# The recurrence's level products as two 64x64 blocks on separate column halves of TensorE

## The chip, the cores and the metric

The program runs on one core of one Trainium2 chip. The metric is the device time of one execution in microseconds; the figure quoted is the median of three.

## The reference

One layer over 1024 latent tokens with 256 context tokens, width 1024: a modulated RMSNorm, one wide input projection, a gated linear recurrence in both directions over 8 heads of 128 features, a pooling mixer, a merge, and a mixture of 16 experts. The change is in the recurrence, which the reference writes in chunks:

```
def step(state, inp):
    qc, kc, vc, gc = inp
    b = jnp.cumsum(gc, axis=2)
    rel = jnp.where(causal[:, :, None], b[:, :, :, None, :] - b[:, :, None, :, :], -jnp.inf)
    scores = jnp.einsum('bhtd,bhsd,bhtsd->bhts', qc, kc, jnp.exp(rel))
    o = (jnp.einsum('bhts,bhsv->bhtv', scores, vc)
         + jnp.einsum('bhtd,bhdv->bhtv', qc * jnp.exp(b), state))
...
ox_f, _ = chunked_recurrence(qx, kxf, ix, gxf, sc_f)
ox_b, _ = chunked_recurrence(flip(qx), flip(kxb), flip(ix), flip(gxb), sc_b)
ox = ox_f + flip(ox_b)
```

So each head needs, for pairs of tokens s and t, the product of key and query weighted by the decay between them.

## The kernel before

The kernel is written engine by engine: each phase is a block in which every engine has its own instruction stream, and counted semaphores (`Steps`: a named step of a head, counted up) order them. Nothing is scheduled by a tool; the order of the code is the order on the engine.

The phase touched is `phase_heads`, a loop over the 8 heads. All operands of the recurrence are float32. A head's 1024 tokens are 8 chunks (`NC`) of 128. The 128x128 scores of a chunk are not built from exponentials of differences but by a tree of 7 levels. First `recur_diagonal` multiplies the token-by-token keys and queries (`ps_x[:, c, :]`, 8 products) and ScalarE copies all of `ps_x` to `scores` (line 937). Then for level l the tokens fall into blocks of 2^(l+1); only the pairs between the two halves of a block are new. ScalarE gathers the keys into `stage` (`gather_pairs`, line 926), TensorE makes the full 128x128 product of each chunk with `pair_ap(q2, ...)` as moving operand (`recur_level`, line 796), and VectorE writes the pairs of that level into `scores` with `copy_predicated` under a mask (line 1063), after it has multiplied keys and queries by the decay of the level (lines 1050 and 1052) and halved the table of decays (line 1059). `pair_ap` picks, for each token, the plane of `q2` that its half of the block needs; at level 0 it changes plane at every element, at level 1 at every second, and so on.

TensorE runs the input projection of the next head between the levels: `task` ("q0", "q1", "a0", ...) is 8 times `matmul3`, 24 products in a reduced-precision float32 form (fp32r) with 512 moving columns (lines 84 to 86; 256 for the context tasks). The order on TensorE in a head is: diagonal, context keys (line 771), level 0, start state (line 786), then one task and one level in turn for levels 1 to 6, then the keys, updates and the output.

Level 0 waits for ScalarE's copy of the diagonal; each later level waits for its gathered keys ("pairs") and for VectorE's masked copy of the level before ("p"), which reads `ps_x`. VectorE's work of a level waits for that level's products (semaphore step "level"). `ps_x` is one buffer, 8 chunks by 128 columns.

A matrix product in float32 shows as two loads and two products in the trace (L796 has 896 of each: 8 heads, 7 levels, 8 chunks, two); an fp32r one shows as one of each. The page writes the stationary columns after the star: 128*128 is a product with 128 columns loaded, 128x128 the moving operand.

Of the kernel before, what the change touches and what calls it, by code (L numbers as in the profile page):

```python
# [30 lines left out]
P = 128  # L31
# [7 lines left out]
NC = T // P  # L39
# [495 lines left out]
def pair_view(t, level, cols, first):  # L535


    half = 1 << level
    step = (cols if first == 0 else -cols) + half
    return [[2 * half, cols // (2 * half)], [step, 2], [1, half]], first * cols, t  # L540


def pair_ap(t, level, first, lo=0, n=T):

    dims, base, tile = pair_view(t, level, T, first)
    dims[0][1] = n // dims[0][0]
    return bass.AP(tile, base + lo, [[2 * T, P]] + dims)
# [11 lines left out]
def phase_heads(nc, dram, keep, ux_head, ux_tail):  # L559
# [15 lines left out]
    BLOCKS = [Q_OFF, FF_OFF, FB_OFF, I_OFF, OG_OFF]  # L575
    HALVES = 2 * len(BLOCKS)
    RING = 5

    LAST_USE = ["q1", "c", "c", "vc", "g1"]
    FILL = [name for name in TASKS if name not in ("c", "vc")]  # L580
# [6 lines left out]
    with ExitStack() as ctx:  # L587
        def sb(name, shape, dt=F32):
            return ctx.enter_context(nc.sbuf_tensor("h_" + name, shape, dt))

        def psum(name, shape):
            return ctx.enter_context(nc.psum_tensor("h_ps_" + name, shape, F32))

        def sem(name):
            return ctx.enter_context(nc.semaphore("h_" + name))

        w_raw = sb("w_raw", [P, RING, KT // 2, P])
        w_head = sb("w_head", [P, RING, KT // 2, P], F32R)
        w_tail = sb("w_tail", [P, RING, KT // 2, P], F32R)
        masks = sb("masks", [P, LEVELS, P], U8)  # L600

        sig = sb("sig", [P, N512])
        q_next = sb("q_next", [P, T])
# [6 lines left out]
        q2 = sb("q2", [P, 2, T])  # L610
        k2 = sb("k2", [P, 2, T])
        stage = sb("stage", [P, T])
# [3 lines left out]
        k_tok = sb("k_tok", [P, NC, P])  # L616
# [10 lines left out]
        ps_x = psum("x", [P, NC, P])  # L627
        ps_o = psum("o", [P, NC, P])
        ps_w = psum("w", [P, NC, P])

        s_raw = [sem(f"w_landed{i}") for i in range(RING)]
        s_mask = sem("masks_landed")
# [28 lines left out]
        def _(sp):  # L661
# [3 lines left out]
            def load_weights(g):  # L665
                for n in range(HALVES):
# [5 lines left out]

                    before = n - RING
                    sp.wait_ge(pool_w.sem, pool_w.after(g, f"tail{before}") if before >= 0 else pool_w.after(g - 1, f"tail{before + HALVES}"))
                    sp.dma_start(w_raw[:, n % RING], w_in[:, k0:k0 + KT // 2, bass.ds(at, P)]).then_inc(s_raw[n % RING], 16)

# [37 lines left out]
        def _(pe):  # L714
# [59 lines left out]
            def recur_diagonal(h):  # L774
                pe.wait_ge(v_p.sem, v_p.after(h, "ksum"))
                pe.wait_ge(act_v.sem, act_v.after(h, "v"))
                for c in range(NC):
                    last = pe.matmul(ps_x[:, c, :], k_tok[:, c, :], q_next[:, c * P:(c + 1) * P], start=True, stop=True)
                last.then_inc(pe_r.sem, 1)

            def recur_start_state(h):
# [7 lines left out]
            def recur_level(h, l):  # L789
                if l == 0:  # L790
                    pe.wait_ge(act_r.sem, act_r.after(h, "diag"))
                else:
                    pe.wait_ge(act_r.sem, act_r.after(h, f"pairs{l}"))
                    pe.wait_ge(v_r.sem, v_r.after(h, f"p{l - 1}"))
                for c in range(NC):
                    last = pe.matmul(ps_x[:, c, :], stage[:, c * P:(c + 1) * P], pair_ap(q2, l, 0, c * P, P), start=True, stop=True)  # L796
                last.then_inc(pe_r.sem, 1)

            def recur_keys(h, plane):
# [37 lines left out]
            def head(h, g):  # L837

                def t(name):
                    if g is not None:  # L840
                        task(g, name)
                    elif name in FILL:
                        task(NH, name, fill=True)

                recur_diagonal(h)
                recur_context_keys(h)
                recur_level(h, 0)
                recur_start_state(h)
                for l, name in enumerate(("q0", "q1", "a0", "a1", "b0", "b1"), 1):
                    t(name)  # L850
                    recur_level(h, l)
                t("c")
                recur_keys(h, 0)
                t("v0")
                recur_updates(h, 0)
                recur_keys(h, 1)
                t("v1")
                recur_updates(h, 1)
                t("vc")
                recur_output(h)  # L860
                if g is not None:
                    turn_values(g)
                t("g0")
                t("g1")
                recur_turn(h)
# [1286 lines left out]
def build(nc, dram):  # L2152

    with ExitStack() as ctx:
        def sb(stack, name, shape, dt=F32):
            return stack.enter_context(nc.sbuf_tensor(name, shape, dt))

        keep = {"cols": sb(ctx, "cols", [P, P]), "ident": sb(ctx, "ident", [P, P]),
                "scale2": sb(ctx, "scale2", [P, KT]), "shift2": sb(ctx, "shift2", [P, KT]),
                "gates": sb(ctx, "gate_rows", [P, 2, D]),  # L2160
                "csil": sb(ctx, "csil", [P, KT, 2]),
                "lb": sb(ctx, "lb", [P, 2, NH]), "olb": sb(ctx, "olb", [P, 2, NH])}
        with ExitStack() as mixer:
            ux_head = sb(mixer, "ux_head", [P, KT, TA], F32R)
            ux_tail = sb(mixer, "ux_tail", [P, KT, TA], F32R)
            phase_modulate(nc, dram, keep, ux_head, ux_tail)
            phase_pool_gates(nc, dram, keep, ux_head, ux_tail)
            phase_heads(nc, dram, keep, ux_head, ux_tail)
        probs_t = sb(ctx, "probs_t", [P, T])
        early = {"best": sb(ctx, "early_best", [NE, CAP]), "where": sb(ctx, "early_where", [NE, CAP], U32)}  # L2170
        with ExitStack() as merge:
            y = sb(merge, "y", [P, KT, T])
            weighed = sb(merge, "weighed", [P, 2, D])
            phase_merge(nc, dram, keep, y, weighed, probs_t)
            phase_project(nc, dram, keep, y, weighed, probs_t, early)
        phase_experts(nc, dram, keep, probs_t, early)
        phase_final(nc, dram)
# [30 lines left out]
```

## Time and profile before

| | us |
|---|---|
| median of three runs | 2118.12 |
| lowest, highest | 2117.78, 2121.77 |
| span of the profiled execution | 2116.1 |
| median less that span (what lies around the span) | 2.0 |
| PE busy in the span | 1856.0 |
| DVE busy in the span | 1286.3 |

The profiled execution is known by its span only; the time of an execution is the span and what lies ahead of it and behind it, here 2.0 us against the median. The phase of the heads reaches from about 326 us to 1135 us of the span. In a timeline row the first number is the start, the second the time from the start of the first to the end of the last of the instructions merged in the row, and `x16` their count. The duration of one product in the trace is longer than the distance to the next one, because products overlap in the pipeline; the distance (here called the step) is what counts on the engine. It is (time of the row less one duration) divided by (count less one).

### The profile page before, as it was taken

Reading aid. Unit: us, or ns where it says so; the run is one execution under the profiler, and the core shown is the slowest. Engines: PE = TensorE matmul, PEld = TensorE weight load, DVE = VectorE, ACT = ScalarE, POOL = GpSimd, SP = SyncE. Lnnn points to the kernel's source line nnn. Section 1 sums busy time; section 2 is a strip of 40 time slices with the busy share of each in tenths; the row PEclk is TensorE's granted clock in tenths of the full one; section 3 lists DMA queues with packets and bytes.
Section 4 is the critical chain, followed back from the end, with each engine's and each line's share of the span. In section 5 each row is a group of like instructions: output and inputs, shape, how many; then the busy total and the mean of one; then the engine's idle time right before and its main releaser. Section 6 shows DMA issues by size and latency. Waiting matters only on the chain. (4 is left out here: it accounts for less than half of the span.)

```text
span 2116.1 us, 25957 instructions
## 1 busy us (share of the span) xinstructions
PE 1856.0 (88%) x9427; PEld 1546.1 (73%) x9427; DVE 1286.3 (61%) x1397; ACT 759.4 (36%) x924; POOL 615.4 (29%) x386
## 2 busy tenths in 40 slices
PE   6689979999999999999986997980699999999992
PEld 1568767888888888888874885870587878787872
DVE  1490005464646464654553886359499999999983
ACT  2300101121322222221313002442377777777752
POOL 0344234241413224132323340005022424242423
PEclk9899989999999999999998998985799999999996
DMA  6212121010101011010105874324499999999995
GB/s 260 93 61 99 70 88 40 26 40 20 45 15 45 20 40 47 13 50 25 45 31 176 262 238 160 130 90 159 173 370 393 379 388 382 387 381 386 385 324 189
DMA packets 172922, 344.94 MB, mean 163 GB/s; under 512 B 9063, under 2 KB 99916, under 8 KB 172750
## 3 DMA queue, kind: packets, MB, share of 16 engines
q1 hardware_dynamic: 161214, 304.51, 39.4%
q0 software_dynamic: 4608, 16.78, 3.1%
q10 hardware_dynamic: 7056, 23.07, 2.9%
q8 instruction: 27, 0.44, 0.1%
q14 instruction: 17, 0.14, 0.0%
HBM read 308.68 MB, written 35.65 MB: 163 GB/s over the span
## 5 line engine op out<-in xcount | busy, mean ns | idle before, releaser
L84 PE MATMUL h_ps_z<-ux_head,h_w_head 128*128 128x512 f32 (+1 forms) x912 | 344.3, 378 | 28.1 <-POOL h_w_tail L700 28.1
L86 PE MATMUL h_ps_z<-ux_head,h_w_tail 128*128 128x512 f32 (+1 forms) x912 | 336.4, 369 | 0.0
L85 PE MATMUL h_ps_z<-ux_tail,h_w_head 128*128 128x512 f32 (+1 forms) x912 | 336.2, 369 | 0.0
L2000 DVE TENSOR_TENSOR e_w_tail<-e_w_raw,e_w_head 128x2048 fp32r<-128x2048 f32 x122 | 272.4, 2282 | 8.5 <-ACT e_w_head L1913 8.4
L1913 ACT ACTIVATE e_w_head<-e_w_raw 128x2048 fp32r<-128x2048 f32 x128 | 236.2, 1904 | 21.8 <-DMA e_w_raw<-in_w_e_gate 14.1
L698 POOL TENSOR_TENSOR h_w_head<-h_w_raw,h_zeros 128x512 fp32r<-128x512 f32 x90 | 109.9, 1221 | 403.9 <-PE h_ps_z L86 400.5
L84 PEld LDWEIGHTS h_ps_z<-ux_head,h_w_head 128*128 128x128 f32 x912 | 173.0, 190 | 57.0 <-issue 17.6
L86 PEld LDWEIGHTS h_ps_z<-ux_head,h_w_tail 128*128 128x128 f32 x912 | 172.7, 189 | 29.3
L1822 POOL TENSOR_TENSOR e_settled<-e_zero_u 128x1 uint32<-128x1 uint32 x16 | 124.1, 7756 | 233.9 <-DVE e_rows L2039 233.9
L85 PEld LDWEIGHTS h_ps_z<-ux_tail,h_w_head 128*128 128x128 f32 x912 | 173.0, 190 | 26.1
L2005 DVE TENSOR_TENSOR e_w_tail<-e_w_raw,e_w_head 128x2048 fp32r<-128x2048 f32 x64 | 143.5, 2284 | 8.1 <-ACT e_w_head L1919 8.1
L796 PEld LDWEIGHTS h_ps_x<-h_q,h_stage 128*128 128x128 f32 x896 | 113.8, 192 | 27.8 <-DVE h_scores L1063 15.5
L796 PE MATMUL h_ps_x<-h_q,h_stage 128*128 128x128 f32 x896 | 119.6, 287 | 16.6 <-DVE h_scores L1063 11.2
L926 ACT ACTIVATE h_stage<-h_k 128x1024 f32<-128x1024 f32 x56 | 64.5, 1151 | 177.5 <-DVE h_k L1050 148.8
L700 POOL TENSOR_TENSOR h_w_tail<-h_w_raw,h_w_head 128x512 fp32r<-128x512 f32 x90 | 125.5, 1394 | 7.1
L1919 ACT ACTIVATE e_w_head<-e_w_raw 128x2048 fp32r<-128x2048 f32 x64 | 118.6, 1903 | 2.1 <-DMA e_w_raw<-in_w_e_down 2.1
L1050 DVE TENSOR_TENSOR h_k<-h_k,h_tot_even 128x1024 f32<-128x1024 f32 x32 | 51.2, 1599 | 111.2 <-PE h_ps_x L796 111.2
L84 PE MATMUL e_ps_down<-e_w_head,e_h_head 128*128 128x512 f32 x256 | 103.5, 404 | 15.4 <-DVE e_w_tail L2005 15.4
L84 PE MATMUL b_ps_z<-ux_head,b_w_head 128*128 128x512 f32 x240 | 95.5, 398 | 20.9 <-POOL b_w_tail L406 14.7
L84 PE MATMUL e_ps_gate<-e_w_head,e_x_head 128*128 128x512 f32 x256 | 102.7, 401 | 8.2 <-DVE e_w_tail L2000 4.2
L86 PE MATMUL e_ps_gate<-e_w_head,e_x_tail 128*128 128x512 f32 x256 | 101.1, 395 | 0.0
L86 PE MATMUL e_ps_down<-e_w_head,e_h_tail 128*128 128x512 f32 x256 | 100.8, 394 | 0.0
(274 smaller groups left out, 3846.0 us busy)
## 6 DMA issues: line engine op xcount, KB each, us to landing
e_w_raw<-in_w_e_gate SPq DMA_DIRECT2D x64, 1024.0 KB, 9.4
e_w_raw<-in_w_e_up SPq DMA_DIRECT2D x64, 1024.0 KB, 7.0
e_w_raw<-in_w_e_down SPq DMA_DIRECT2D x64, 1024.0 KB, 6.5
h_w_raw<-in_w_in SPq DMA_DIRECT2D x90, 256.0 KB, 2.9
m_w_mod<-in_w_mod SPq DMA_DIRECT2D x16, 1024.0 KB, 5.7
wmod<-in_w_mod SPq DMA_DIRECT2D x4, 2048.0 KB, 16.2
m_gate<-scr_gates SPq DMA_DIRECT2D x16, 512.0 KB, 4.4
b_w_raw<-in_w_in SPq DMA_DIRECT2D x15, 512.0 KB, 3.9
```

The costliest lines, as they stand in the source:

```text
L84: pe.matmul(out, w[0], x[0], start=start, stop=False)
L85: pe.matmul(out, w[0], x[1], start=False, stop=False)
L86: return pe.matmul(out, w[1], x[0], start=False, stop=stop)
L698: pool.tensor_tensor(w_head[:, slot], w_raw[:, slot], zeros[:, 0:1].unsqueeze(2).broadcast_to([P, KT // 2, P]), ALU.add).then_inc(pool_w.s ...
L700: pool.tensor_tensor(w_tail[:, slot], w_raw[:, slot], w_head[:, slot].bitcast(F32), ALU.subtract).then_inc(pool_w.sem, 1)
L796: last = pe.matmul(ps_x[:, c, :], stage[:, c * P:(c + 1) * P], pair_ap(q2, l, 0, c * P, P), start=True, stop=True)
L926: act.activation(stage[:], pair_ap(k2, l, 0), ACT.Copy).then_inc(act_r.sem, 1)
L1822: pool.tensor_tensor(settled[:, 1:2], zero_u[:], zero_u[:], ALU.add).then_inc(pool_out, 1)
L1913: act.activation(w_head[:, n % SPLIT], w_raw[:, n % RAW], ACT.Copy).then_inc(act_gu.sem, 1)
L1919: act.activation(w_head[:, (2 * NCH + c) % SPLIT], w_raw[:, (2 * NCH + c) % RAW], ACT.Copy).then_inc(act_d.sem, 1)
L2000: v.tensor_tensor(w_tail[:, n % SPLIT], w_raw[:, n % RAW], w_head[:, n % SPLIT].bitcast(F32), ALU.subtract).then_inc(v_gu.sem, 1)
L2005: v.tensor_tensor(w_tail[:, (2 * NCH + c) % SPLIT], w_raw[:, (2 * NCH + c) % RAW], w_head[:, (2 * NCH + c) % SPLIT].bitcast(F32), ALU.subt ...
```

## The change

The diagonal and levels 0 to 5, in which all pairs lie inside a block of 64 tokens or fewer, are computed as two products for each chunk in place of one: the tokens 0 to 63 and the tokens 64 to 127 of the chunk. Each has 64 stationary columns, 64 moving columns and all 128 features as contraction, and writes one diagonal 64x64 block of `ps_x[:, c, :]`. The program marks them as tiles of 128 rows by 64 columns of the array, at column 0 and at column 64. Level 6 keeps the full product. The other two quarters of `ps_x` are not written; the masks of levels 0 to 5 do not select them, and level 6's mask selects all of them.

```diff
+    HALF = P // 2
...
                 for c in range(NC):
-                    last = pe.matmul(ps_x[:, c, :], k_tok[:, c, :], q_next[:, c * P:(c + 1) * P], start=True, stop=True)
+                    for lo in (0, HALF):
+                        last = pe.matmul(ps_x[lo:lo + HALF, c, lo:lo + HALF], k_tok[:, c, lo:lo + HALF],
+                                         q_next[:, c * P + lo:c * P + lo + HALF], start=True, stop=True)
                 last.then_inc(pe_r.sem, 1)
...
-                for c in range(NC):
-                    last = pe.matmul(ps_x[:, c, :], stage[:, c * P:(c + 1) * P], pair_ap(q2, l, 0, c * P, P), start=True, stop=True)
+                if 2 << l <= HALF:
+                    for c in range(NC):
+                        for lo in (0, HALF):
+                            last = pe.matmul(ps_x[lo:lo + HALF, c, lo:lo + HALF], stage[:, c * P + lo:c * P + lo + HALF],
+                                             pair_ap(q2, l, 0, c * P + lo, HALF), start=True, stop=True)
+                else:
+                    for c in range(NC):
+                        last = pe.matmul(ps_x[:, c, :], stage[:, c * P:(c + 1) * P], pair_ap(q2, l, 0, c * P, P), start=True, stop=True)
                 last.then_inc(pe_r.sem, 1)
```

On TensorE at the start of a head, before (ISA and REGISTER_ALU rows are the sequencer's own waits and sums; `x8` counts matrix products, of which each is two loads and two products in the trace):

```order
L776 REGISTER_ALU
L778 MATMUL h_ps_x<-h_q_next,h_k_tok 128x128 x8
L766 REGISTER_ALU
L767 ISA
L768 ISA
L771 MATMUL h_ps_w<-ident,h_f_next 128x128 x4
L791 ISA
L796 MATMUL h_ps_x<-h_q,h_stage 128x128 x8
L782 REGISTER_ALU
L786 MATMUL h_ps_w<-h_v_tok,h_kc_tok 128x128 x4
```

and the same place now:

```order
L777 REGISTER_ALU
L780 MATMUL h_ps_x<-h_q_next,h_k_tok 64x64 x16
L767 REGISTER_ALU
L768 ISA
L769 ISA
L772 MATMUL h_ps_w<-ident,h_f_next 128x128 x4
L794 ISA
L801 MATMUL h_ps_x<-h_q,h_stage 64x64 x16
L785 REGISTER_ALU
L789 MATMUL h_ps_w<-h_v_tok,h_kc_tok 128x128 x4
```

Nothing has moved: the diagonal and level 0 stand where they stood, with 16 products of 64x64 in place of 8 of 128x128. On TensorE at level 5, between the task "b0" and the task "b1", before:

```order
L793 REGISTER_ALU
L794 REGISTER_ALU
L796 MATMUL h_ps_x<-h_q,h_stage 128x128 x8
L740 REGISTER_ALU
L84 MATMUL h_ps_z<-ux_head,h_w_head 128x512
```

and now:

```order
L796 REGISTER_ALU
L797 REGISTER_ALU
L801 MATMUL h_ps_x<-h_q,h_stage 64x64 x16
L741 REGISTER_ALU
L84 MATMUL h_ps_z<-ux_head,h_w_head 128x512
```

The burst is still followed at once by the full-width products of the next task; level 6, one task later, still reads `L805 MATMUL h_ps_x<-h_q,h_stage 128x128 x8`. No instruction of another engine is added, removed or moved, and no wait.

## Rows read from the trace of the kernel before

**Rows 1.** The head of the page: span and instructions
```profile
span 2116.1 us, 25957 instructions
```

**Rows 2.** Window of head 1: length; PE, PEld, DVE, ACT, POOL busy; clock, DMA, GB/s
```profile
451.00:549.00 98.00, 93.83 (x566) 82.89 (x566) 52.38 (x70) 25.13 (x51) 28.48 (x22) 1.00 0.11 33
```

**Rows 3.** Waits in all heads (waited for: us, times, longest)
```profile
DVE h_k L1050 <- PE h_ps_x L796: 164.3, 56, 9.9
...
PE h_ps_x L796 <- DVE h_scores L1063: 11.2, 16, 1.1
...
PE h_ps_x L796 <- ACT h_scores L937: 5.4, 8, 0.7
```

**Rows 4.** Line 796 in all heads: min/median/max ns of one
```profile
L796 PEld LDWEIGHTS h_ps_x<-h_q,h_stage x896: 186/192/197, 353.9 to 1085.9; 128*128 128x128 f32 x180
L796 PE MATMUL h_ps_x<-h_q,h_stage x896: 272/275/423, 353.9 to 1086.0; 128*128 128x128 f32 x180
```

**Rows 5.** Timeline of PE round the level 4 products, head 0 (start, us)
```profile
386.67 0.40 PE L86 MATMUL h_ps_z<-ux_head,h_w_tail 128*128 128x512 f32 x1
386.90 1.95 PE L796 MATMUL h_ps_x<-h_q,h_stage 128*128 128x128 f32 x16
...
388.92 0.40 PE L85 MATMUL h_ps_z<-ux_tail,h_w_head 128*128 128x512 f32 x1
```

**Rows 6.** Timeline, level 1 products of head 0, loads (PEld) and products
```profile
363.59 1.98 PEld L796 LDWEIGHTS h_ps_x<-h_q,h_stage 128*128 128x128 f32 x16 [0.78 <-DVE h_scores L1063]
363.59 2.19 PE L796 MATMUL h_ps_x<-h_q,h_stage 128*128 128x128 f32 x16 [0.36 <-DVE h_scores L1063]
...
365.85 0.40 PE L85 MATMUL h_ps_z<-ux_tail,h_w_head 128*128 128x512 f32 x1
```

**Rows 7.** Timeline of PE, level 0 products of head 0 and what follows
```profile
353.94 2.92 PE L796 MATMUL h_ps_x<-h_q,h_stage 128*128 128x128 f32 x16 [0.68 <-ACT h_scores L937]
356.69 1.06 PE L786 MATMUL h_ps_w<-h_v_tok,h_kc_tok 128*128 128x128 f32 x8
```

**Rows 8.** Line 288, 2 stationary columns and 512 moving ones, all
```profile
L288 PE MATMUL ps_u<-wmod,csil x48: 592/592/1057, 14.4 to 37.6; 128*2 128x512 f32 x48
```

**Rows 9.** Timeline, the same line, products and one of its loads
```profile
31.21 2.31 PE L288 MATMUL ps_u<-wmod,csil 128*2 128x512 f32 x5
31.64 0.09 PEld L288 LDWEIGHTS ps_u<-wmod,csil 128*2 128x2 f32 x1 [0.34 <-issue]
```

**Rows 10.** Line 1474, 128 stationary columns and 1 moving: durations of one
```profile
L1474 PE MATMUL o_ps_logits<-o_ones,weighed x32: 167/250/250, 1301.3 to 1304.7; 128*128 128x1 f32 x32
```

**Rows 11.** Timeline of PE, the same line
```profile
1301.32 3.63 PE L1474 MATMUL o_ps_logits<-o_ones,weighed 128*128 128x1 f32 x32
```

**Rows 12.** Line 295, the smallest transposes: durations of one
```profile
L295 PEld LDWEIGHTS ps_col<-ident,mod_rows x16: 133/136/138, 30.9 to 53.0; 2*128 2x128 f32 x16
L295 PE MATMUL ps_col<-ident,mod_rows x16: 195/197/219, 30.9 to 53.0; 2*128 2x2 f32 x16
```

**Rows 13.** Timeline, four of these transposes in a row
```profile
38.17 0.32 PEld L295 LDWEIGHTS ps_col<-ident,mod_rows 2*128 2x128 f32 x4 [0.86 <-issue]
38.17 0.41 PE L295 MATMUL ps_col<-ident,mod_rows 2*128 2x2 f32 x4
```

**Rows 14.** Timeline, one transpose into 16 columns between full-width products
```profile
1364.25 0.39 PE L86 MATMUL o_ps_out<-o_w_head,o_y_tail 128*128 128x512 f32 x1
1364.25 0.09 PEld L1510 LDWEIGHTS o_ps_probs<-ident,o_probs 128*16 128x16 f32 x1
1364.48 0.27 PE L1510 MATMUL o_ps_probs<-ident,o_probs 128*16 128x128 f32 x1
1364.48 0.19 PEld L84 LDWEIGHTS o_ps_out<-o_w_head,o_y_head 128*128 128x128 f32 x1
...
1364.59 0.19 PEld L85 LDWEIGHTS o_ps_out<-o_w_tail,o_y_head 128*128 128x128 f32 x1
1364.82 0.39 PE L85 MATMUL o_ps_out<-o_w_tail,o_y_head 128*128 128x512 f32 x1
```

## Prediction

> **What bounds the kernel now.** I read the head of the page first: a span of 2116.1 us [rows 1], 2.0 us below the median of 2118.12. All sums below are made against this execution, and the difference found is added to the median. The change touches only TensorE's bursts of the recurrence, so the next view is the windows of the heads: a head takes 98.00 us, PE is busy for 93.83 of them at a granted clock of 1.00 of full speed (the 2.4 GHz level), VectorE for 52.38 [rows 2]. TensorE is the engine that sets the pace. The waits say how strictly: VectorE waits for the level products 56 times in 8 heads, 7 a head, 164.3 us together; the level products wait for VectorE 16 times (2 a head, levels 1 and 3) and for ScalarE 8 times (level 0), never over 1.1 us [rows 3].
>
> From this follows the price of a burst. A level's burst frees two things at its end: the next task on TensorE itself, and VectorE's work of the level, on which the next burst waits. Whichever of the two is longer, the next burst starts that much after the end of this one. So **every microsecond that a burst gains or loses is a microsecond of the head**, hidden by nothing, and the same holds for the diagonal, behind which ScalarE's copy and level 0 wait. That makes 56 changed bursts: the diagonal and levels 0 to 5 in 8 heads.
>
> **What a burst costs now.** The timeline round level 4 shows 16 products in 1.95 us [rows 5]; one lasts 275 ns [rows 4]; the step is (1.95 - 0.275) / 15 = 0.112 us, and 16 steps are 1.787 us. As a check, from the first product to the task's second one are 388.92 - 386.90 = 2.02 us, which is 16 x 0.112 and one step of a 512-column product, 0.23 (386.67 to 386.90). Level 1 starts from an idle engine: its loads come every (1.98 - 0.192) / 15 = 0.119 us, and of the 2.26 us to the task's second product 16 x 0.119 and 0.23 leave 0.13 us, about one load in the open [rows 4, 6]. Level 0, whose moving operand changes plane at every element, needs 356.69 - 353.94 = 2.75 us; less a first load of 0.11, the step is 0.165 us [rows 7].
>
> **What sets the step.** Two things could: streaming the columns, or loading them. Streaming: with 512 moving columns the step is (2.31 - 0.592) / 4 = 0.4295 us [rows 8, 9], so each column costs (0.4295 - 0.112) / 384 = 0.83 ns, and a product of 64 columns should take 0.112 - 64 x 0.83 ns = 0.059 us. Loading: with a single moving column the step is still (3.63 - 0.250) / 31 = 0.109 us [rows 10, 11], so 128 columns need about 0.11 us to load. A load of 16 columns lasts 0.09 us against 0.192 [rows 4, 14], 0.91 ns a column, so 64 columns need about 0.054 us. Both halve together, and neither falls below half.
>
> **What the change makes of it.** The products are twice as many (32 in a burst in place of 16) and each has half the columns loaded and half the columns streamed. If they run one behind the other, the work is the same, and what is new is overhead. Three things don't halve.
>
> The first is the fixed part of a step, which gives 0.059 and not 0.056. Nor does the trace of before show any pair of load and product faster than the small transposes: their loads come every (0.32 - 0.136) / 3 = 0.061 us and their products every (0.41 - 0.197) / 3 = 0.071 us [rows 12, 13]. So the bounds of the new step, run in order, are 0.059 and 0.071; I take 0.060, near the lower end, since the transposes load 128 columns each, and the loads' 0.061 is the better measure of the two (the first product's duration is modelled). The second is the way out: the 128-column load of whatever follows now stands behind a product of 0.060 and sticks out to 0.112. The third is a gain: three bursts a head start from a wait, and their first load is half as long, 0.056 us less each.
>
> For one head:
> - diagonal and levels 2 to 5, five bursts: 31 x 0.060 + 0.112 = 1.972 us against 1.787, +0.185 each, +0.93
> - level 1: 1.972 against 16 x 0.119 = 1.90, +0.07 (its penalty for the moving operand halves with the columns)
> - level 0: 31 x 0.0825 + 0.112 = 2.67 against 2.64, +0.03
> - first loads in the open: -3 x 0.056 = -0.17
>
> That is +0.86 us a head and **+6.9 us in 8 heads**: 2118.1 + 6.9 = 2125.0 us. With a step of 0.059 the same sum is 5 x 0.154 + 0.04 + 0.03 - 0.17 = +0.67 us a head, +5.4; with 0.065 it is +14.3 (1.79 a head); with 0.071, 5 x 0.526 + 0.41 + 0.03 - 0.17 = 2.90, +23.2 us. Nothing else is added: the other engines' instructions and the waits are as before, and the product after the burst is full-width as before. Level 6 is not changed.
>
> Going to a 64-column tile and back is costed at nothing. The row for that is the one transpose with 16 stationary columns between full-width products: it starts 0.23 us after the product before it, a plain step of such a product, and the second product behind it starts 1364.82 - 1364.48 = 0.34 us later, which is the transpose's own 0.11 (the two loads at 1364.48 and 1364.59) and one step of 0.23 [rows 14]. Neither the way in nor the way out shows a gap. The Trainium skill speaks against this change here: "TensorEngine Tiling (Array Packing)", Key Properties, says that a change of the tiling mode drains TensorE. By that rule this transpose should show a gap on both sides, and the trace does not agree, to 0.01 us; the rule is carried as a rival below.
>
> **Rivals.**
>
> *The two halves work at the same time.* The blocks lie on different columns, load different columns and write different partitions. If the load and the product of one half run beside those of the other, the step falls towards 0.030 and level 0's towards 0.041. Then the five bursts need 31 x 0.030 + 0.112 = 1.04 us, -0.75 each, level 1 -0.86, level 0 31 x 0.041 + 0.112 = 1.38 against 2.64, -1.26, the first loads -0.17: -6.0 us a head, -48 us, 2070 us. It decides the sign once the mean step is under 0.055, where the sum is zero (6 x 31 x step = 10.3). Against it: each half gets two products in a row (high and low part of the weights), so the overlap must reach over two loads; the loads set the pace as much as the products; and nothing in the trace of before comes faster than 0.061. If the sequencer can't feed more than half of that, the gain is about -24 us, 2094. For it: nothing in the trace excludes it, since no two neighbours there use different columns. "TensorE: Matmul & The Clock Gate", The mechanism, in the Trainium skill reports just this, products on different column tiles started some 4 ns apart and 2.38 times the speed with three of them; the trace of before has no such pair, so it can't agree or disagree.
>
> *The products of half width, in order, a little cheaper.* With a step between 0.053 and 0.058 the sum lies within 4.2 us of nothing, 0.2% of the time, which is about what a measurement of this kernel can tell from no change. That is the reading if 0.061 for the transposes is the load of 128 columns and no floor.
>
> *The change of tile drains the engine.* Then each burst pays twice what the pipeline holds: a product's 0.275 us less its step of 0.112, 0.16 us, and the load that can't be hidden, about 0.08: 0.24 x 2 x 56 = +27 us on top of the 6.9, 2152 us. Against it stands the transpose, which pays neither [rows 14]. Worse still would be a tile whose load can't run beside its own product: a step of 0.059 + 0.054 gives 32 x 0.113 = 3.6 us a burst, about +1.8 in each of 56, +100 us, 2220. Against it: in a product with only 2 stationary columns the next load starts with it, at 31.64, and the products follow every 0.4295 us all the same [rows 9].
>
> **How the numbers follow.** One behind the other: 0.54 in all, of which 0.36 with a step over 0.058 (slower by over 0.2%; its own range 2122 to 2138) and 0.18 within 0.2%. Both halves at the same time, wholly or in part: 0.38 (faster). Drained or serialised: 0.08 (slower). So faster 0.38, same 0.18, slower 0.44. The likeliest is the first, 2125. The range has to take in most of the second case, whose times go from 2070 to 2114, and the whole of the first: 2076 to 2138 leaves out the fullest overlap (0.06), steps near the upper bound and the drains (0.11).
>
> **What the profile after would show.** 32 loads and products a burst, 64 columns each, 896 more products in the diagonal and levels 0 to 5 altogether; no new wait. In a burst of level 2 to 5, a merged row of about 1.86 + 0.22 us if the forecast holds, some 0.9 + 0.22 if the halves overlap; the row of line 780 and of line 801 gives the step directly. Level 0 tells it best, since its stream is long: 2.56 us of steps in order, 1.3 overlapped, anything between if the products overlap and the loads don't. The distance from the last product of the task before to the first of the burst shows a drain: 0.23 without. The windows of the heads should be about 99 us long in place of 98. The forecast is wrong if the step leaves 0.059 to 0.065, and wrong in kind if products of the two halves start closer than the streaming of 64 columns allows.

## The result

The changed kernel takes 2088.62 us (median of 4 runs, 2087.14 to 2092.33) against 2118.66 (4 runs, 2117.78 to 2121.77; the three of before and a fourth): a ratio of 0.9855, interval 0.9841 to 0.9869, 30 us faster. The forecast was 2125.0 and slower, so its sign was wrong; the time is inside its range, in the part that was there for the rival of overlapping halves, so the range does not speak for the forecast.

The head of the page after:

```profile
span 2090.5 us, 27749 instructions
```

The span is 25.6 us shorter than in [rows 1]; this profiled execution (2092.33) is the slowest of the four. The next row is the timeline summary of the diagonal's products over all heads (duration of one, then first and last start), of before and of after:

```profile
L778 PE MATMUL h_ps_x<-h_q_next,h_k_tok x128: 272/275/275, 350.9 to 1035.4; 128*128 128x128 f32 x128
```

```profile
L780 PE MATMUL h_ps_x<-h_q_next,h_k_tok x256: 222/222/271, 352.4 to 1008.6; 128*64 128x64 f32 x128
```

Take off the length of the last burst (1.7 and 0.9 us) and divide by 7, and a head takes 97.5 us before and 93.6 after: 3.9 us a head, 31 in 8 heads. That is the difference of the medians. The two spans differ by less, because the phases behind the heads, which the change doesn't touch, took 5.8 us longer in this execution (980.8 against 975.0 us from the first product of the mixer on), and head 0 begins 1.5 us later. The runs below scatter there as widely, from 976 to 983.

A window about head 2 (the third) after, in the columns of [rows 2] (94.00 us long in place of 98.00, at the same granted clock of 1.00):

```profile
540.00:634.00 94.00, 89.61 (x698) 77.08 (x698) 53.76 (x71) 25.00 (x50) 33.62 (x22) 1.00 0.11 34
```

VectorE and GpSimd have the same work in a head as before and are busy for longer: 53.76 against 52.38 and 33.62 against 28.48. That matters below. Now the level 4 burst of head 0, PE and its loads, to be laid beside [rows 5]:

```profile
385.45 0.39 PE L86 MATMUL h_ps_z<-ux_head,h_w_tail 128*128 128x512 f32 x1
385.76 1.01 PEld L801 LDWEIGHTS h_ps_x<-h_q,h_stage 128*64 128x64 f32 x32 [0.35 <-issue]
385.77 1.15 PE L801 MATMUL h_ps_x<-h_q,h_stage 128*64 128x64 f32 x32
386.85 0.19 PEld L84 LDWEIGHTS h_ps_z<-ux_head,h_w_head 128*128 128x128 f32 x1
386.85 0.50 PE L84 MATMUL h_ps_z<-ux_head,h_w_head 128*128 128x512 f32 x1
...
387.18 0.39 PE L85 MATMUL h_ps_z<-ux_tail,h_w_head 128*128 128x512 f32 x1
```

and the durations of one, beside [rows 4]:

```profile
L801 PEld LDWEIGHTS h_ps_x<-h_q,h_stage x1536: 132/138/143, 354.7 to 1047.3; 128*64 128x64 f32 x192
L801 PE MATMUL h_ps_x<-h_q,h_stage x1536: 222/222/289, 354.7 to 1047.3; 128*64 128x64 f32 x192
```

Three things are to be seen. First, **the step**: 32 products in 1.15 us, (1.15 - 0.222) / 31 = 0.030 us each, and the loads (1.01 - 0.138) / 31 = 0.028. The forecast had 0.060 for both. Twice as many products take a little over half the time.

Second, **two gaps that were not there before**. The first product starts 385.77 - 385.45 = 0.32 us after the task's product, where a plain step is 0.23 [rows 5]: 0.09 lost. The last product starts at 385.77 + 0.93 = 386.70, and the first full-width load at 386.85, after another 0.15 us in which nothing starts. Before, from the burst's last product (386.90 + 1.95 - 0.275 = 388.58) to the task's second one were 0.34 us [rows 5]; now, from 386.70 to 387.18, they are 0.48, so 0.14 to 0.15 are lost here.

Third, the balance. From the task's last product to its second one behind the burst: 387.18 - 385.45 = 1.73 us now, 388.92 - 386.67 = 2.25 before [rows 5]. A burst that stands between two full-width stretches gained 0.52 us. Without the gaps (0.24) it would have been 0.76, as the rival had it (0.75).

How the step comes about is seen in one burst (level 4 of head 2), merged over its first three, four and six products:

```profile
572.89 0.33 PE L801 MATMUL h_ps_x<-h_q,h_stage 128*64 128x64 f32 x3
...
572.89 0.34 PE L801 MATMUL h_ps_x<-h_q,h_stage 128*64 128x64 f32 x4
...
572.89 0.39 PE L801 MATMUL h_ps_x<-h_q,h_stage 128*64 128x64 f32 x6
```

Each lasts 0.222, so the third starts 0.11 us in, the fourth 0.12 and the sixth 0.17: products start in twos, 0.01 us apart, and each two come 0.05 to 0.06 us behind the two before them, which is the forecast's step for one half. (The first two are further ahead; the duration of a burst's first product is modelled.) "TensorE: Matmul & The Clock Gate", The mechanism, in the Trainium skill describes such starts, some 4 ns apart, on tiles in different rows of the array. Here two tiles in different columns start alike, to the 0.01 us that the rows give.

Level 0 and level 1 of head 0, beside [rows 7] and [rows 6]:

```profile
354.71 1.56 PE L801 MATMUL h_ps_x<-h_q,h_stage 128*64 128x64 f32 x32 [0.54 <-ACT h_scores L946]
356.20 1.16 PE L789 MATMUL h_ps_w<-h_v_tok,h_kc_tok 128*128 128x128 f32 x8
...
363.86 1.22 PE L801 MATMUL h_ps_x<-h_q,h_stage 128*64 128x64 f32 x32 [1.03 <-DVE h_scores L1072]
```

Level 0 takes 356.20 - 354.71 = 1.49 us in this head and in every other, against 2.75: its long stream of 0.165 a step ran at (1.56 - 0.222) / 31 = 0.043. The eight start-state products behind it take 0.10 more than before (1.16 against 1.06 [rows 7]), which leaves a gain of 1.16. Level 1, from its first product to the task's second one, takes 1.49 in place of 2.26. The level products' waits for VectorE in all heads, beside [rows 3]:

```profile
PE h_ps_x L801 <- DVE h_scores L1072: 15.0, 16, 1.5
```

The level products still wait for VectorE only twice a head, but for 15.0 us in place of 11.2. And a wait is new, behind the diagonal (head 2):

```profile
539.83 1.15 PE L780 MATMUL h_ps_x<-h_q_next,h_k_tok 128*64 128x64 f32 x32
539.94 1.54 ACT L935 ACTIVATE h_stage<-h_k 128x1024 f32<-128x1024 f32 x1 [4.08 <-PE h_ps_w L843]
...
541.37 1.01 ACT L946 ACTIVATE h_scores<-h_ps_x 128x1024 f32<-128x1024 f32 x1
541.40 0.66 PE L772 MATMUL h_ps_w<-ident,h_f_next 128*128 128x128 f32 x4 [0.42 <-DVE h_out L1117]
...
542.44 1.56 PE L801 MATMUL h_ps_x<-h_q,h_stage 128*64 128x64 f32 x32 [0.38 <-ACT h_scores L946]
```

and the copy of the diagonal before (head 1):

```profile
450.50 1.02 ACT L937 ACTIVATE h_scores<-h_ps_x 128x1024 f32<-128x1024 f32 x1 [0.26 <-PE h_ps_x L778]
```

The diagonal's last product starts after 0.93 us, but the context keys behind it need a buffer that VectorE's `out` gives back, and start 1.57 us after the diagonal's first product, where before it was 1.79. They are not what level 0 waits for, though: they are done with 0.38 us to spare, and level 0 starts with the end of ScalarE's copy of the diagonal. Before, that copy waited for the diagonal; now it has to wait for ScalarE's own gather of the keys (line 935), which stands ahead of it on the engine and ends at 541.48. From the diagonal's first product to level 0's are 2.61 us now and 3.07 before (448.51 to 451.58), 0.46 won where the diagonal itself is 0.80 shorter.

**The sum for a head**, as medians over the 8 heads: levels 2, 4 and 5, 3 x -0.52 = -1.55; level 0, -1.16; level 1, -0.77, with 0.06 given back to its wait; level 3, -0.70, of which its wait takes back 0.51; the diagonal up to level 0's first product, -0.46, with 0.09 given back ahead of its first product. Together some -4.0, against the 3.9 found.

### The profile page after: what moved, and what is told of

Read it like the earlier page. It is cut to its first block and busy times, and to the rows that moved or that the text cites. A ratio compares the mean times of both kernels' runs of the same rounds, so it can differ in the third digit from the quotient of the medians.

```text
span 2090.5 us, 27749 instructions
## 1 busy us (share of the span) xinstructions
PE 1825.1 (87%) x10323; PEld 1501.9 (72%) x10323; DVE 1293.0 (62%) x1397; ACT 758.9 (36%) x924; POOL 650.3 (31%) x386
## 5 line engine op out<-in xcount | busy, mean ns | idle before, releaser
L701 POOL TENSOR_TENSOR h_w_tail<-h_w_raw,h_w_head 128x512 fp32r<-128x512 f32 x90 | 161.3, 1792 | 7.0
L1059 DVE TENSOR_TENSOR h_k<-h_k,h_tot_even 128x1024 f32<-128x1024 f32 x32 | 57.9, 1809 | 90.5 <-PE h_ps_x L801 60.7
L85 PE MATMUL e_ps_gate<-e_w_tail,e_x_head 128*128 128x512 f32 x256 | 101.2, 395 | 0.0
L85 PE MATMUL e_ps_down<-e_w_tail,e_h_head 128*128 128x512 f32 x256 | 100.7, 393 | 0.0
```

Of the source, the lines that this page charges most:

```text
L85: pe.matmul(out, w[0], x[1], start=False, stop=False)
L701: pool.tensor_tensor(w_tail[:, slot], w_raw[:, slot], w_head[:, slot].bitcast(F32), ALU.subtract).then_inc(pool_w.sem, 1)
L1059: v.tensor_tensor(pair_ap(k2, l, 0), pair_ap(k2, l, 0), total_ap(src, l, width, 0, 1, 0), ALU.mult).then_inc(v_r.sem, 1)
```

## The experiments

Each kernel was timed beside the kernel before on the same chip, and the ratio given is to that. Edits are made to the changed kernel unless said otherwise. The theory after the result: two products run at once because neighbours in the queue use different column halves; crossing between widths drains the array; and part of the gain is lost where VectorE sets the pace.

**The order of the products.** The forecast's first branch was right if this kernel keeps the old pace.

```
-for c in range(NC):
-    for lo in (0, HALF):
+for lo in (0, HALF):
+    for c in range(NC):
```

> The changed kernel with its order turned: in each burst all eight lower halves first, then all eight upper halves. Theory (the two halves load and stream at the same time, as neighbours in the stream): neighbours are now on the same columns, so the products run one behind the other at a step of 0.059 us, the merged row of a level burst lasts about 2.05 us instead of 1.15, and the time is about 2125 us. Rival (products of half the width are cheaper by themselves, wherever they lie): the row stays at 1.15 us and the time at 2089 us.

Measured: 2122.98 us (10 runs, 2120.27 to 2128.34), ratio 1.0011 (1.0001 to 1.0021). The level 4 burst:

```profile
388.25 1.90 PE L801 MATMUL h_ps_x<-h_q,h_stage 128*64 128x64 f32 x32
```

The step is (1.90 - 0.222) / 31 = 0.054 us, with the same products, loads, tiles and gaps. So the small blocks by themselves gain nothing; what gains is that a neighbour lies on the other half. It is also the kernel that the forecast described: it is 2.3 us slower than the kernel before beside it (0.2 to 4.5), where the forecast had 6.9.

**Half of the work left out.**

```
-for lo in (0, HALF):
+for lo in (0,):
```

> Leaves out the upper half (tokens 64 to 127 of each chunk) of the diagonal and of levels 0 to 5; the lower half stays. Theory of overlap: the second half costs nothing beside the first, so 16 load and product pairs on one half need as long as 32 on two: steps of 0.059 us, a row of about 1.11 us against 1.15, time 2087 to 2089 us. Rival (each pair costs 0.030 us in order): the row is 0.69 us, 0.46 less in 56 bursts, and the time about 2065 us.

Measured: 2078.17 us (4 runs), ratio 0.9801 (0.9785 to 0.9817), some 10 us under the changed kernel, with which the overlap should have made it level. The burst, though:

```profile
382.86 1.01 PEld L801 LDWEIGHTS h_ps_x<-h_q,h_stage 128*64 128x64 f32 x16 [0.35 <-issue]
382.86 1.15 PE L801 MATMUL h_ps_x<-h_q,h_stage 128*64 128x64 f32 x16
...
PE h_ps_x L801 <- DVE h_scores L1072: 7.3, 16, 1.1
```

16 products take 1.15 us, exactly as long as 32 with both halves, and so do the loads: the second half is free, which settles the overlap. Of the missing 10 us 7.7 are in the last row: the waits for VectorE are 7.3 us, not 15.0. Most of that comes ahead of level 3. At level 2 of head 2 a split of GpSimd (line 701) starts at 554.95 in this run and takes 2.38 us, and VectorE's `k` (line 1059) starts at 554.96 and takes 1.23. In the changed kernel the same two start at 559.06 and 559.08 and take 1.28 and 2.35 (their rows stand under "GpSimd later"). They start within 0.02 us of each other in both runs, and one of them takes nearly as long as both together: GpSimd's here, VectorE's there. Which of the two it is seems to hang on a hundredth of a microsecond; no run tests that by itself. It led to the experiments on GpSimd below.

**The way in and out.** One chunk of levels 1 to 5 is put back to full width, in the middle of the burst and then at its end.

```
 for c in range(NC):
+    if c == 4 and l >= 1:
+        last = pe.matmul(ps_x[:, c, :], stage[:, c * P:(c + 1) * P], pair_ap(q2, l, 0, c * P, P), start=True, stop=True)
+        continue
     for lo in (0, HALF):
```

> In levels 1 to 5 the fifth chunk is made by one full-width product, in the middle of the burst of halves: two more changes between tile widths in each of 40 bursts. Theory (a change of width drains the engine, 0.23 us for the way in and out together, read from the bursts of the changed kernel): 0.23 more for the two changes and 0.10 more for the full-width chunk, 0.33 us a burst, +13 us at most, 2095 to 2102 us, with a gap of about 0.15 us before the load of the full-width product and after it. Rival (the gaps belong to the burst's semaphore or to the task's product behind it): 0.10 us a burst, 2093 us, and no gap in the middle.

Measured: 2104.68 us (4 runs), ratio 0.9931 (0.9914 to 0.9947), some 16 us above the changed kernel, 0.40 in each of 40 bursts, a little more than the 0.33 expected, and above the 2095 to 2102 given.

```profile
385.16 0.69 PE L804 MATMUL h_ps_x<-h_q,h_stage 128*64 128x64 f32 x16
385.77 0.49 PE L801 MATMUL h_ps_x<-h_q,h_stage 128*128 128x128 f32 x2
386.19 0.57 PE L804 MATMUL h_ps_x<-h_q,h_stage 128*64 128x64 f32 x12
```

The last narrow product before the wide chunk starts (0.69 - 0.222) = 0.47 us in, at 385.63, the wide one at 385.77; then two wide products, and the narrow ones again at 386.19. With `c == NC - 1` in place of `c == 4`:

> As the run with one full-width chunk amid levels 1 to 5, but with that chunk last in the burst, so that the number of changes of width stays as in the changed kernel. Theory (a change of width costs, not the burst's end): the gap of 0.15 us stands before the full-width product inside the burst and is gone before the task behind it; the burst grows by 0.10 us only, 40 bursts, 2091 to 2093 us. Rival (the gap belongs to the end of the burst, with its semaphore): it stays before the task's load.

Measured: 2091.21 us (4 runs), ratio 0.9862 (0.9845 to 0.9878), as expected.

```profile
385.19 1.04 PE L804 MATMUL h_ps_x<-h_q,h_stage 128*64 128x64 f32 x28
386.15 0.49 PE L801 MATMUL h_ps_x<-h_q,h_stage 128*128 128x128 f32 x2
386.37 0.19 PEld L84 LDWEIGHTS h_ps_z<-ux_head,h_w_head 128*128 128x128 f32 x1
```

The gap has moved to where the width changes (narrow 385.19 + 0.82 = 386.01 to wide 386.15) and is gone ahead of the task, whose first load starts at 386.37, with the last wide product (386.15 + 0.49 - 0.275). So the gap belongs to the change of width and not to the task or to the end of a burst.

**Why [rows 14] showed no gap.** In the kernel before, line 1510, the one narrow transpose, becomes an ordinary product of the same operands.

```
-pe.transpose(ps_p[0:NE, 0:P], probs[:], ident[:]).then_inc(pe_route.sem, 1)
+pe.matmul(ps_p[0:NE, 0:P], probs[:], ident[:], start=True, stop=True).then_inc(pe_route.sem, 1)
```

> The kernel before, where the small transpose of line 1510 (16 stationary columns, between full-width products) is written as an ordinary product with the identity; it gives the same numbers and shows as two loads and two products. It tells why the row of this line showed no gap. Theory (an ordinary product in a narrow tile drains the engine on its way in and out, a transpose does not): its first load no longer starts with the product before it but some 0.3 us later, and the next full-width load 0.15 us after its last product. Rival (only tiles of two different column places drain): no gap, as with the transpose. The time stays at 2119 to 2121 us either way, 8 places.

Measured: 2123.67 us in a single run, against 2121.23 for the kernel before, which says nothing of the time. The same place:

```profile
1368.26 0.39 PE L86 MATMUL o_ps_out<-o_w_head,o_y_tail 128*128 128x512 f32 x1
...
1368.57 0.39 PE L1510 MATMUL o_ps_probs<-ident,o_probs 128*16 128x128 f32 x2
1368.89 0.19 PEld L84 LDWEIGHTS o_ps_out<-o_w_head,o_y_head 128*128 128x128 f32 x1 [0.21 <-issue]
```

Now the narrow product starts 1368.57 - 1368.26 = 0.31 us after the wide one, against 0.23 as a transpose, and the load behind it waits 0.21. The row on which the forecast put the price at nothing was of a form that doesn't pay it. Ordinary products agree with the Trainium skill's rule ("TensorEngine Tiling (Array Packing)", Key Properties) that a change of tiling mode drains the engine; this transpose didn't show it.

**GpSimd later.** The level 2 stretch of head 2 on VectorE and GpSimd, before:

```profile
566.24 1.95 PE L796 MATMUL h_ps_x<-h_q,h_stage 128*128 128x128 f32 x16
566.49 1.04 POOL L698 TENSOR_TENSOR h_w_head<-h_w_raw,h_zeros 128x512 fp32r<-128x512 f32 x1 [14.45 <-PE h_ps_z L86]
...
568.32 1.65 DVE L1050 TENSOR_TENSOR h_k<-h_k,h_tot_even 128x1024 f32<-128x1024 f32 x1 [2.45 <-PE h_ps_x L796]
...
574.68 1.49 PE L796 MATMUL h_ps_x<-h_q,h_stage 128*128 128x128 f32 x11 [1.02 <-DVE h_scores L1063]
```

and after:

```profile
557.79 1.15 PE L801 MATMUL h_ps_x<-h_q,h_stage 128*64 128x64 f32 x32
557.95 1.04 POOL L699 TENSOR_TENSOR h_w_head<-h_w_raw,h_zeros 128x512 fp32r<-128x512 f32 x1 [7.14 <-PE h_ps_z L86]
...
559.06 1.28 POOL L701 TENSOR_TENSOR h_w_tail<-h_w_raw,h_w_head 128x512 fp32r<-128x512 f32 x1
559.08 2.35 DVE L1059 TENSOR_TENSOR h_k<-h_k,h_tot_even 128x1024 f32<-128x1024 f32 x1 [1.95 <-PE h_ps_x L801]
...
566.14 1.15 PE L801 MATMUL h_ps_x<-h_q,h_stage 128*64 128x64 f32 x32 [1.53 <-DVE h_scores L1072]
```

GpSimd's splits of the task's weights start with the burst in both. The burst now ends 0.8 us sooner, so VectorE's `k` starts with GpSimd's second split (0.02 us behind it) and not 0.7 us into it, and takes 2.35 us in place of 1.65. From the start of `k` to the level 3 products are 566.14 - 559.08 = 7.06 us in place of 574.68 - 568.32 = 6.36, and those products wait 1.53 in place of 1.02. To test it, GpSimd's splits from the sixth of a head on are held until level 2's table of decays (`t2`) is halved:

```
+if n == RING:
+    pool.wait_ge(v_r.sem, v_r.after(h, "t2"))
```

> The changed kernel with one wait more on GpSimd: the sixth weight split of a head (and all behind it) starts only after VectorE's table step of level 2. Theory (VectorE's level 2 is slow, 7.0 us against 4.2 at level 1, because GpSimd's two splits run beside it): its span falls to about 4.2 us, the wait of 1.5 us before level 3 goes, level 3's VectorE work grows to 5 us and still hides: 1.5 us a head, 2077 us. Rival (level 2 is slow by its own access pattern): the span stays near 6 us and the time at 2089 us.

Measured: 2075.44 us (4 runs, 2073.92 to 2077.43), ratio 0.9788 (0.9771 to 0.9804).

```profile
553.86 1.22 DVE L1061 TENSOR_TENSOR h_k<-h_k,h_tot_even 128x1024 f32<-128x1024 f32 x1 [1.95 <-PE h_ps_x L803]
...
559.32 1.15 PE L803 MATMUL h_ps_x<-h_q,h_stage 128*64 128x64 f32 x32
...
PE h_ps_x L803 <- DVE h_scores L1074: 3.9, 8, 1.0
```

That is the 2077 expected, to 0.1%. `k` takes 1.22 us, the level 3 products no longer wait, and only level 1's 8 waits are left, 3.9 us in place of 15.0. The same wait, put into the kernel before:

> The kernel before with the same wait on GpSimd. Theory: the wait of 1.0 to 1.2 us before level 3 goes, 8 to 9 us in all, 2110 us. Rival: no change, 2119 us. If both this and the run on the changed kernel gain, the difference of their gains is what the collision took from the change, about 3 us.

Measured: 2110.05 us (4 runs), ratio 0.9946 (0.993 to 0.9963). It is worth 11.6 us there and 13.2 on top of the change (14 by the ratios). So the collision was there all along, and the change sharpened it: by the waits for VectorE by 15.0 - 11.2 = 3.8 us in all heads, by these times by 1.6 to 3, which the intervals don't tell from 3.8 or from nothing.

**Narrower still.** The diagonal and levels 0 to 4 as 32x32 blocks.

```
+side = QUARTER if 2 << l <= QUARTER else HALF
...
-for lo in (0, HALF):
+for lo in range(0, P, side):
```

> The diagonal and levels 0 to 4 as four blocks of 32x32 on four column quarters, level 5 as two halves. Theory of overlap, if four tiles work at once too: 16 groups of four, each as long as one load of 32 columns, about 0.033 us: a burst of 0.75 us as a row against 1.15, 0.4 less in 48 bursts, 2070 us, less what levels 1 and 3 lose to VectorE's waits. Rival (TensorE is fed no faster than now, 0.030 us a pair, so 64 pairs need 1.9 us): a row of 2.1 us and about 2130 us. Between them, a floor of 0.015 us a pair gives the row of now and 2089 us.

Measured: 2095.04 us (4 runs), ratio 0.9893 (0.9873 to 0.9913), slower than halves.

```profile
440.98 0.28 PE L781 MATMUL h_ps_x<-h_q_next,h_k_tok 128*32 128x32 f32 x9 [1.41 <-issue]
444.28 0.68 PE L781 MATMUL h_ps_x<-h_q_next,h_k_tok 128*32 128x32 f32 x55 [3.03 <-issue]
...
462.55 0.76 PE L803 MATMUL h_ps_x<-h_q,h_stage 128*32 128x32 f32 x64
...
PE h_ps_x L781 <- issue: 24.3, 12, 3.1
```

The burst does what it should, 64 products in 0.76 us. But at the start of the later heads TensorE stands for 4 us in two pieces, ahead of the diagonal and 9 products into it, and waits for nothing that the profile shows. This is where the program has jumped back to the head's first instruction. (The branch that closes the loop has a record of its own: 3.9 to 4.4 us long in six of its seven turns here, 0.2 in the changed kernel.) The engine also comes back slower: from 446 to 450 us its granted clock is 0.50, the 1.2 GHz level, after the stop, where the changed kernel has 1.00. Two theories: the 32-column tiles, or the length of the loop's body. Quarters in levels 0, 2 and 4 alone:

> Levels 0, 2 and 4 as four blocks of 32x32, everything else as in the changed kernel: 1.5 times the products of those three bursts, so TensorE's loop body has 192 instructions more and not 384. Theory (four tiles work at once, and the run with quarters everywhere lost its gain to a stall of 4.3 us at each jump back of the loop, which comes only with a long body): bursts of levels 0, 2, 4 shorter by 0.40 us each, the jump back at 0.2 us, 2080 us. Rival (any growth of the body stalls the jump): 4 us a head lost, 2105 us or more.

Measured: 2098.1 us (4 runs), ratio 0.9887 (0.9866 to 0.9908): the stall is there as before (`PE h_ps_x L781 <- issue`: 23.7 us), and the time lies between the theory's 2080 and the rival's 2105. Then a body as long, with no quarters: level 4's products are made four times.

```
-for c in range(NC):
+for c in [c for _ in range(4 if l == 4 else 1) for c in range(NC)]:
```

> The changed kernel with the products of level 4 made four times over into the same place (same result), all in halves: 192 instructions more in TensorE's loop body, as in the run with quarters at levels 0, 2 and 4, but no 32-column tile. Theory (length of the body alone makes the jump back stall): the jump takes about 4 us in place of 0.2, and the head's diagonal waits 3 us for instructions; with 2.9 us of added products a head, about 2088 + 23 + 25 = 2136 us. Rival (the 32-column tiles do it): the jump stays at 0.2 us and the time at 2111 us.

Measured: 2142.3 us (2 runs, 2141.39 and 2143.21), ratio 1.0098 (1.0077 to 1.0118).

```profile
PE h_ps_x L780 <- issue: 22.7, 12, 2.8
```

The stall is that of the two kernels with quarters. So no narrow tile is needed; length is enough. By the trace's records a turn of the loop has 1356 products and loads of TensorE in the changed kernel and 1420 in the one of the last experiment, which don't stall, and 1548 (this one and the one before it) and 1740 (quarters everywhere), which do.

**Level 0 alone** in halves, diagonal and levels 1 to 5 at full width (`if l == 0:`):

> Only level 0 as two halves; diagonal and levels 1 to 5 as before. Level 0 is the burst with the longest stream (moving operand in single elements). Theory: from the first product to the load behind it 1.59 us against 2.75, 1.16 less in 8 heads: 9 us, 2111 us. Rival (a shorter level 0 is eaten by VectorE's level 0 work, on which level 1 waits): 2116 us or more.

Measured: 2113.89 us (7 runs), ratio 0.9963 (0.9951 to 0.9975). The ratio makes it 7.8 us for 8 bursts, 5.3 to 10.4; the 1.16 us by which the burst is shorter would make 9.3, which is inside. Level 0 is some quarter of the change's gain.

**Quarters at level 0, splits later.** The body stays under the length that stalls.

```
+side = P // 4 if l == 0 else HALF
```

> The changed kernel with GpSimd's later splits, and level 0 as four blocks of 32x32: 64 instructions more in TensorE's loop body. Theory (the jump back stalls only from some length between this and 192 more): 0.4 us less at level 0 in 8 heads, 2072 us against 2075.4. If the limit lies lower: a stall of about 4 us a head and 2095 us.

Measured: 2075.21 us (4 runs), ratio 0.9779 (0.9762 to 0.9795), no gain over the kernel with later splits alone.

```profile
538.44 3.11 DVE L1062 TENSOR_TENSOR h_k<-h_k,h_tot_even 128x1024 f32<-128x1024 f32 x1 [1.23 <-PE h_ps_x L804]
539.53 6.32 POOL L701 TENSOR_TENSOR h_w_tail<-h_w_raw,h_w_head 128x512 fp32r<-128x512 f32 x1
...
PE h_ps_x L804 <- DVE h_scores L1075: 7.9, 8, 1.1
```

The 3 us that were expected of it didn't come. There was no stall, but level 1's waits went from 3.9 to 7.9 us: VectorE's level 0 work now sets the pace, beside a split of GpSimd, and `k` takes 3.11 us where with later splits alone it takes 2.44 at this place (1.22 undisturbed). The gain of the shorter burst is lost behind it.

## Why the prediction was wrong

- **The engine that bounds.** Right: all of the difference is in TensorE's bursts, at an unchanged granted clock.
- **The failed step is "What the change makes of it": "If they run one behind the other".** The two halves don't. The mean step is 0.030 us and not 0.060 [rows 5], and it is so for products and for loads. The order by half, where neighbours share a half, brought back 0.054 and 2123 us. What misled was the argument against the rival: that nothing in the trace comes faster than 0.061. No row of before had neighbours on different columns, so those rows bounded one tile's pace and not two tiles'. It was lack of evidence counted as evidence, and the rival was given 0.38 where the break-even at a step of 0.055 left it almost any overlap to win by.
- **The in-order sum** had the sign for the kernel that it describes, but not the size: +6.9 us forecast, +2.3 (0.2 to 4.5) measured in the order by half. That 2123.0 stands so near 2125.0 is in part luck, since misses cancel: the mean step was 0.054 and not 0.060, the change of width that it had left out costs 0.24 a burst, and the waits for VectorE shrank from 11.2 to 8.5 us.
- **The change of width costed at nothing** was the second miss. It costs 0.09 us in and 0.15 out, 0.24 a burst, half of what the drain rival had (0.24 each way). It is paid where the width changes between ordinary products; the transpose of [rows 14] was the wrong row to read it from. At 7 bursts in 8 heads it would be 13 us, less where a burst waits anyhow.
- **"Every microsecond that a burst gains or loses is a microsecond of the head"** held for levels 0, 1, 2, 4 and 5. It failed at level 3, whose wait took back 0.51 of 0.70, since a burst that ends sooner shifts VectorE's work against GpSimd's and made it 0.7 us longer; and at the diagonal, whose 0.80 shrank to 0.46, since the copy of it has to wait for ScalarE's gather. [rows 3] showed a wait at level 3; what sets its length, and what stands next at the diagonal if it gets shorter, was not asked, as the forecast expected it longer.
- **From the rival's -6.0 us a head to -4.0.** Given back: at levels 2, 4 and 5 0.70 (three changes of width and back), at level 0 0.16, at level 1 0.21 with its wait, at level 3 0.62 with its wait, at the diagonal 0.38 with its wait. These are 2.1 us, of which some 1.2 are the changes of width, 0.6 waits for VectorE and 0.3 the wait for ScalarE.
- **The quoted speedup.** The 2.38 for three column tiles, which the forecast puts under The mechanism, stands in the same page of the Trainium skill under Measured speedup vs the span model. The two column tiles here give 1.9 (0.112 us for a full-width product against 2 x 0.030 for its two halves).

What stays open: why the transpose doesn't pay the change of width, what in a longer body makes the jump stall, and what decides whether VectorE or GpSimd waits for the other.

## What to carry to other kernels

A block-diagonal product of two 64x64 blocks runs in a little over half the time of one 128x128 block here (0.060 us against 0.112) when the blocks are issued in turn, one on each column half; issued one half after the other it gains nothing. Put as many narrow products as possible between two changes of width, for each pair of changes cost 0.24 us. Before spending the gain, look for the engine that follows each burst, and for what it has to do first: here, moving one GpSimd task out of VectorE's way was worth 13 us on top (2075.4 us, the fastest kernel here with its variant at 2075.2), nearly half as much as the change itself.

## What the runs showed of the hardware

- Loads overlap as the products do: 32 loads of 64 columns for two column halves in 1.01 us, as long as 16 for one. Four 32-column tiles go further: 64 pairs in 0.76 us.
- A VectorE operation of 128x1024 fp32 takes 1.22 us alone and up to 3.11 beside a GpSimd operation, and the second half of a 128x512 split of GpSimd 1.28 us undisturbed and up to 6.32 beside VectorE. Started within 0.02 us of each other, one took its own time (1.23 or 1.28) and the other 2.38 or 2.35.
- TensorE's jump back to the start of a loop cost about 4 us more once a turn held 1548 recorded products and loads, at 1420 not, and the granted clock was 0.50 for some us after it.
- Products in a burst of two column tiles start in twos, 0.01 us apart. A product at full width behind a narrow one, or the other way round, starts 0.15 or 0.09 us late; a transpose into 16 columns did not.
